# A hybrid decoder layer: first output group on four banks, gated pool products made in the gate stage, residual loaded by column group

**Profiler page.** One profiled execution on the slowest core, in us unless ns is written; L12 is line 12 of the kernel. 1 busy time (PEld: TensorE's weight loads), 2 busy tenths in 40 slices (PEclk: granted clock), 3 DMA queues, 4 the chain that ended last, 5 costly groups with the idle time before them and its releaser, 6 DMA issues.

```text
span 2196.6 us, 39210 instructions
## 1 busy us (share of the span) xinstructions
PE 2127.5 (97%) x14380; PEld 2010.2 (92%) x14380; DVE 1173.5 (53%) x1377; ACT 739.0 (34%) x893; POOL 390.3 (18%) x521
## 2 busy tenths in 40 slices
PE   7999999999999999999999999999998899999995
PEld 5888888899999999999989999899998799999995
DVE  3544454455555545666776666555557644444443
ACT  4433333332323233333322332233333333333332
POOL 0100000011110010235661112322224300000000
PEclk9999999999999999999999999999999999999998
DMA  6677777755545565566656756777778855544453
GB/s 186 181 204 208 210 205 208 220 158 145 153 142 142 161 190 169 172 197 184 208 167 179 206 179 209 224 236 225 230 219 283 256 152 150 153 150 148 149 153 109
DMA packets 339538, 407.47 MB, mean 186 GB/s; under 512 B 17340, under 2 KB 317692, under 8 KB 338520
## 3 DMA queue, kind: packets, MB, share of 16 engines
q1 hardware_dynamic: 297080, 296.62, 46.0%
q0 software_dynamic: 26208, 87.82, 12.8%
q10 hardware_dynamic: 16192, 22.29, 3.0%
HBM read 376.66 MB, written 34.13 MB: 187 GB/s over the span
## 4 chain that ended last, share of the span: by engine, by line
PE 93%; DVE 2%; DMA 2%; ACT 1%; issue 0%; POOLq 0%; ACTq 0%; POOL 0%; DVEq 0%; SPq 0%
PE bank L256 22%; PE bank L257 22%; PE bank L258 22%; PE bank L243 11%; PE bank L244 6%; PE wide L1082 2%; PE wide L679 1%; PE wide L1237 1%; DMA raw<-w_out 1%; PE wide L1250 1%; DVE lo L231 1%; PE wide L1267 1%; PE wide L656 1%; DMA raw<-w_in 1%; PE wide L553 1%
## 5 line engine op out<-in xcount | busy, mean ns | idle before, releaser
L256 PE MATMUL bank<-XX,hi 128*128 128x320 f32 x3392 | 1075.2, 317 | 22.8 <-DVE lo L231 11.2
L231 DVE TENSOR_TENSOR lo<-raw,hi 128x1024 fp32r<-128x1024 f32 (+1 forms) x552 | 707.6, 1286 | 701.9 <-ACT hi L227 701.3
L257 PE MATMUL bank<-XX,hi 128*128 128x320 f32 x3392 | 1052.6, 310 | 0.0
L258 PE MATMUL bank<-XX,lo 128*128 128x320 f32 x3392 | 1052.5, 310 | 0.0
L227 ACT ACTIVATE hi<-raw 128x1024 fp32r<-128x1024 f32 (+1 forms) x552 | 576.5, 1052 | 915.2 <-PE bank L258 554.4
L256 PEld LDWEIGHTS bank<-XX,hi 128*128 128x128 f32 x3392 | 640.5, 189 | 33.1 <-issue 15.3
L257 PEld LDWEIGHTS bank<-XX,hi 128*128 128x128 f32 x3392 | 640.8, 189 | 2.1
L258 PEld LDWEIGHTS bank<-XX,lo 128*128 128x128 f32 x3392 | 640.0, 189 | 0.0
L243 PE MATMUL bank<-XX,hi 128*128 128x512 f32 x1024 | 363.4, 400 | 0.0
L244 PE MATMUL bank<-XX,lo 128*128 128x256 f32 x1024 | 288.7, 282 | 0.0
L243 PEld LDWEIGHTS bank<-XX,hi 128*128 128x128 f32 x1024 | 193.3, 189 | 48.1
(11 more groups left out here) (235 smaller groups left out, 1323.7 us busy)
## 6 DMA issues: line engine op xcount, KB each, us to landing
raw<-w_in SPq DMA_DIRECT2D x416, 512.0 KB, 3.8
raw<-w_out SPq DMA_DIRECT2D x128, 512.0 KB, 3.7
deck<-cache_k POOLq DMA_DIRECT2D x64, 256.0 KB, 4.1
projT<-stg ACTq DMA_DIRECT2D x36, 320.0 KB, 2.9
keep<-cache_v POOLq DMA_DIRECT2D x40, 256.0 KB, 3.4
deck<-cache_v POOLq DMA_DIRECT2D x24, 256.0 KB, 3.2
xN<-x_prompt ACTq DMA_DIRECT2D x8, 512.0 KB, 10.5
ipg<-cache_idx_k POOLq DMA_DIRECT2D x64, 64.0 KB, 2.6
```

The lines of the kernel that those rows point to most:

```text
L231: nc.vector.tensor_tensor(lo[:, slot, :, 0:width], raw[:, slot, :, 0:width], hi[:, slot, :, 0:width].bitcast(F32), ALU.subtract).then_inc( ...
L256: nc.tensor.matmul(sums, wh, XH[:, k, :], start=first, stop=False)
L257: nc.tensor.matmul(sums, wh, XL[:, k, :], start=False, stop=False)
L258: mm = nc.tensor.matmul(sums, wl, XH[:, k, :], start=False, stop=last)
```

**Old kernel.**

| | us |
|---|---|
| time, median of 3 runs (2191.02 to 2195.86) | 2191.25 |
| profiled execution, its own time | 2198.32 |
| its span | 2196.6 |
| PE busy | 2127.5 (97%) |
| DVE busy | 1173.5 (53%) |
| ACT busy | 739.0 (34%) |
| POOL busy | 390.3 (18%) |

**Task.**

```python
h = rmsnorm(x) @ w_in          # columns: q | k | v | g_a | idx_q | idx_w | idx_k | u | g_b
o_a = sparse_attention(q, k, v, idx_q, idx_w, idx_k)      # 2048 channels, 16 heads
o_b = (window_mean(u) - u) @ w_pool[group] * pool_scale    # 2048 channels, 4 groups
mix = concat([o_a * silu(g_a), o_b * silu(g_b)])          # 4096 channels
y   = rmsnorm(x + mix @ w_out) * final_g
```

**Modification.**

- `out`, first quad: its 16 chunks go on four banks, the k-tiles of the pool branch (0 to 3 of each half's 8 chunk positions) for both halves first, then those of attention. The last half-quad of `ga` reads k in the rotated order, so that the k-tiles that the pool groups overwrite are free first.
- The pool output `obuf` is multiplied with the gate by VectorE inside `gb`, and the product goes to `projT`; `mixT` with its stores and loads is gone, and so are GpSimd's products of the four pool groups.
- The first half's gate is made one to two chunks later, behind the splits of those chunks, and ScalarE stores it three chunks later; the last gate of `ga` is made inside `out`'s first quad, at chunks 2 to 4.
- Mixing: groups 0 and 1 at chunks 13 and 14 of `ga`'s last quad, 2 and 3 at chunks 0 and 1 of `out`, 4 to 7 at chunks 6 to 9. All loads of the groups are issued by GpSimd.
- The sample queries (`qS`) are loaded from ScalarE's queue at the start of `ga`, not by GpSimd after the first pages of `cache_v`.
- The residual is loaded by 512-column groups, one ahead of each output quad, not whole.

```diff
-    mixT = dram("mixT", (POOLW // P, P, N))
...
+        def chunk_at(name, j, first=False, last=False):
+            if name == "out" and first:
+                return j // 4 % 2, j % 4 + j // CH * 4, KT // 2
+            half = j // CH
+            return half, j % CH, KT // 2 if name == "out" or (name == "ga" and last and half) else 0
+        def chunk_src(name, q, place):
             w, col = segs[name][:2]
-            return w_rows[w][:, KK * (j % CH) if name != "out" else (KK * (j % CH) + KT // 2) % KT:, :][
-                :, 0:KK, ds(q * (4 * P) + (col + (j // CH) * 2 * P), 2 * P)]
+            half, pos, rot = place
+            return w_rows[w][:, (KK * pos + rot) % KT:, :][:, 0:KK, ds(q * (4 * P) + (col + half * 2 * P), 2 * P)]
...
+            peeled = name == "out"
+            if peeled:
+                quad(0, True)
+            with sp.Fori(int(peeled), n - 1) as q:
+                quad(q)
+            quad(n - 1, False, True)
...
-            rot = KT // 2 if name == "out" else 0
             for j in range(QC):
-                half = j // CH
-                if j % CH == 0:
+                half, pos, rot = chunk_at(name, j, first, last)
+                if pos == 0:
                     pe.wait_ge(evac[half], q + (quad0 + half))
                 if before:
                     before(pe, j)
-                at_ = (pe, q * QC + (c0 + j), (c0 + j) % SLOTS, j % CH, (2 * half, 2 * half + 1))
+                at_ = (pe, q * QC + (c0 + j), (c0 + j) % SLOTS, pos, (2 * half, 2 * half + 1))
...
+                if gate and j == CH + 2:
+                    gate_store(act, name, q, 0, gate)
+                if gate and j == QC - 1 and not open_end:
+                    gate_store(act, name, q, 1, gate)
+        def gate_store(act, name, q, half, gate):
+            _, _, gated, steps, _ = gate
+            act.wait_ge(gated, q * (2 * steps) + (half + 1) * steps)
+            act.dma_start(tiles(projT, q * 4 + (segs[name][5] + 2 * half), 2), stg[half][:]).then_inc(stored[half], 16)
+        def gate_open(dve, q, half, gate):
+            ex, exped, gated, steps, _ = gate
+            n = q * (2 * steps) + half * steps
+            dve.wait_ge(exped, q * 2 + (half + 1))
+            nc.vector.tensor_scalar(ex, ex, 1.0, None, ALU.add).then_inc(gated, 1)
+            dve.wait_ge(gated, n + 1)
+            nc.vector.reciprocal(ex, ex).then_inc(gated, 1)
+        def gate_close(dve, q, half, gate):
+            ex, _, gated, steps, branch = gate
+            n = q * (2 * steps) + half * steps
+            dve.wait_ge(gated, n + 2)
+            nc.vector.tensor_tensor(stg[half][:], stg[half][:], ex, ALU.mult).then_inc(gated, 1)
+            if branch:
+                out_, ready = branch
+                dve.wait_ge(gated, n + 3)
+                dve.wait_ge(ready, q * 4 + (2 * half + 2))
+                nc.vector.tensor_tensor(stg[half][:], stg[half][:], out_[:, 2 * half:2 * half + 2, :],
+                                        ALU.mult).then_inc(gated, 1)
...
+            ends = {chunk_at(name, j, first)[0]: j for j in range(QC)}
             for j in range(QC):
                 k = j + AHEAD_SPLIT
                 if not (last and k >= QC):
                     lo_chunk(dve, q * QC + (c0 + k), (c0 + k) % SLOTS)
-                if j % CH == CH - 1:
-                    half = j // CH
+                if j in ends.values():
+                    half = chunk_at(name, j, first)[0]
...
-                if gate and j % CH == CH - 1:
-                    ex, exped, gated = gate
-                    n = q * 6 + 3 * half
-                    dve.wait_ge(exped, q * 2 + (half + 1))
-                    nc.vector.tensor_scalar(ex, ex, 1.0, None, ALU.add).then_inc(gated, 1)
-                    dve.wait_ge(gated, n + 1)
-                    nc.vector.reciprocal(ex, ex).then_inc(gated, 1)
-                    dve.wait_ge(gated, n + 2)
-                    nc.vector.tensor_tensor(stg[half][:], stg[half][:], ex, ALU.mult).then_inc(gated, 1)
+                if gate and j == CH:
+                    gate_open(dve, q, 0, gate)
+                if gate and j == CH + 1:
+                    gate_close(dve, q, 0, gate)
+                if gate and j == QC - 1 and not open_end:
+                    gate_open(dve, q, 1, gate)
+                    gate_close(dve, q, 1, gate)
...
-                    group_store(q)
...
-                act_segment(act, "gb", act_weave(1), gate=(gex, exped_b, gated_b))
+                act_segment(act, "gb", act_weave(1), gate=(gex, exped_b, gated_b, 4, (obuf, w_ev)))
...
-            STEPS = len(spots) // 2
-            om = [spots[2 * (m % STEPS)] for m in range(MIX)]
-            gm = [spots[2 * (m % STEPS) + 1] for m in range(MIX)]
-            UP_FRONT = 3
...
-            def load_mix(eng, m):
+            def load_mix(pool, m):
                 if m < HALF:
-                    eng.dma_start(om[m], tiles(mixT, 4 * m, 4)).then_inc(f_in[m], 16)
-                    eng.dma_start(gm[m], tiles(projT, T_GB + 4 * m, 4)).then_inc(f_in[m], 16)
+                    pool.dma_start(om[m], tiles(projT, T_GB + 4 * m, 4)).then_inc(f_in[m], 16)
                 else:
                     k = 4 * (m - HALF)
                     for half in range(2):
-                        eng.wait_ge(stored[half], 16 * (segs["ga"][4] + m - HALF + 1))
-                    eng.dma_start(om[m][:, :, 0:T_P], tiles(oT, k, 4)[:, :, 0:T_P]).then_inc(f_in[m], 16)
-                    eng.dma_start(gm[m], tiles(projT, T_GA + k, 4)).then_inc(f_in[m], 16)
+                        pool.wait_ge(stored[half], 16 * (segs["ga"][4] + m - HALF + 1))
+                    pool.dma_start(om[m][:, :, 0:T_P], tiles(oT, k, 4)[:, :, 0:T_P]).then_inc(f_in[m], 16)
+                    pool.dma_start(gm[m], tiles(projT, T_GA + k, 4)).then_inc(f_in[m], 16)
             def gate_branch(pool, m):
                 pool.wait_ge(f_in[m], 32)
-                if m < HALF:
-                    ins = nc.gpsimd.tensor_tensor(om[m], om[m], gm[m], ALU.mult)
-                else:
-                    k = 4 * (m - HALF)
-                    nc.gpsimd.tensor_tensor(om[m][:, :, 0:T_P], om[m][:, :, 0:T_P], gm[m][:, :, 0:T_P], ALU.mult)
-                    ins = nc.gpsimd.tensor_tensor(om[m][:, :, T_P:N], qS[:, k:k + 4, :], gm[m][:, :, T_P:N], ALU.mult)
+                k = 4 * (m - HALF)
+                nc.gpsimd.tensor_tensor(om[m][:, :, 0:T_P], om[m][:, :, 0:T_P], gm[m][:, :, 0:T_P], ALU.mult)
+                ins = nc.gpsimd.tensor_tensor(om[m][:, :, T_P:N], qS[:, k:k + 4, :], gm[m][:, :, T_P:N], ALU.mult)
...
-                act.wait_ge(f_mul, m + 1)
+                if m < HALF:
+                    act.wait_ge(f_in[m], 16)
+                else:
+                    act.wait_ge(f_mul, m - HALF + 1)
+                act.wait_ge(chunk_used, segs["out"][3] - CH + m + 1)
                 nc.scalar.activation(XH[:, k0:k0 + 4, :], om[m], ACT.Copy).then_inc(f_hi, 1)
...
+                    if j in (13, 14):
+                        mix(eng, j - 13)
                 return last_weave
-            def first_mix(act):
-                act.wait_ge(chunk_used, segs["out"][3])
-                act_mix(act, 0)
-            def mix_weave(mix):
+            def mix_weave(mix, gating):
                 def weave(eng, q, j):
-                    if j < MIX - UP_FRONT:
-                        mix(eng, UP_FRONT + j)
+                    if j < 2:
+                        mix(eng, j + 2)
+                    gating(eng, j)
+                    if 6 <= j < 10:
+                        mix(eng, j - 2)
                 return weave
+            def act_gating(act, j):
+                if j == 4:
+                    gate_store(act, "ga", NQ - 1, 1, gate)
+            def dve_gating(dve, j):
+                if j == 2:
+                    gate_open(dve, NQ - 1, 1, gate)
+                if j == 3:
+                    gate_close(dve, NQ - 1, 1, gate)
...
-                        dve.wait_ge(f_x, 48)
+                        dve.wait_ge(f_x, q * 48 + 48)
...
-                sp.wait_ge(a_st, 16 * H)
-                sp.wait_ge(e_pv, NB_S)
-                sp.wait_ge(f_in[2], 32)
-                for m in range(HALF, MIX):
-                    if m >= STEPS:
-                        sp.wait_ge(f_lo, m - STEPS + 1)
-                    load_mix(sp, m)
                 load_segment(sp, "out")
...
-                pool.wait_ge(gated_b, 6 * NG)
-                pool.dma_start(qS, projT[T_Q:T_Q + H, :, T_P:N].rearrange("h p n -> p h n")).then_inc(e_in, 16)
...
-                pool.wait_ge(w_st, 16 * NG)
+                for half in range(2):
+                    pool.wait_ge(stored[half], 16 * segs["ga"][4])
                 pool.wait_ge(e_kt, NB_S * PAGES)
                 pool.wait_ge(e_kn, NB_S * 2)
-                for m in range(2):
+                for m in range(HALF):
                     load_mix(pool, m)
-                for m in range(2):
```

(129 more changed lines are left out.)

3 lines of the change are left out of this document (removed).

**Predicted.** TensorE, busy for 97% of the span, sets the end, so only its waits and slow clock can be won. 27 us of waits + 7 of clock - 6 of new waits = 28 us less, 2163 us, range 2155 to 2176.

**Effect.** Run time went down by 1.4%.

The changed kernel takes 2161.11 us (median of 4 runs, 2157.46 to 2164.82) against 2191.59 us for the kernel before on the same chip: ratio 0.9857, 95% interval 0.9832 to 0.9881, so 30.5 us less by the medians. Its profiled execution took 2157.46 us, with a span of 2155.7 us.

A forecast was written before the change was run, and what follows sets the result against it.

The forecast's parts named there:

- three places: Where `out` begins, where `ga` begins and in `gb`: TensorE's waits there, together 27 us, were to go.
- The first output quad: Where `out` begins: waits of 2.8 us for the first mixed group and 8.8 us for XX go.
- The residual: Where `out` begins: 6.0 us wait for a split, from weights queued behind the whole residual, goes with column-group loads.
- the three waits at the start of `out`: Where `out` begins: 2.8 us for the first mixed group, 8.8 us for XX, 6.0 us for a split; 17.6 us gone.
- The queries: Where `ga` begins: 5.2 us wait for the sample queries should cost nearly nothing once ScalarE issues the load.
- The gate behind the splits: In `gb`: one split came 4.4 us late behind a gate; the gate now follows the splits, removing that wait.
- The clock: Over the three places: an estimated 7 us back from TensorE's granted clock, 3.6 us of slow clock where `out` begins.
- The new waits: First quad of `out`: last gate's chain late for chunk 11 and VectorE slowed; 6 us of new waits, clock included.

**Why the prediction was right, and which of its terms were off.**

The forecast was 2163 us, 28 us less; the kernel takes 2161.11 us, 30.5 us less. The main cause: TensorE, busy for 97% of the span, stood waiting for 27 us at three places and ran at half clock after them; the change takes 23 us of waits and some 11 us of slow clock away, new waits already counted. The largest single part, 12 to 14 us, comes from the first output quad: on four banks it takes the pool half of k first, so that every attention group is wanted four chunks later. In the traces the stretch from the end of the gate stage `ga` to the end of the first output quad went from 89.6 to 69.1 us, `ga` from 306.5 to 298.6 and `gb` from 268.1 to 263.2; the rest of `out` took 395.2 and 395.3 us.

**The first output quad: the largest single part, confirmed.** The prediction said that the waits of 8.8 and 2.8 us for mixed rows of k would go, since the pool groups are ready early and attention is wanted only eight chunks into the quad (four later than on two banks). The 2.8 us went, and of the 8.8 us 1.6 stayed. With only the residual, the query load and the gate moved, both waits stayed (8.8 and 2.8 us), that stretch took 81.7 us, and the kernel 2172.46 us. So the two parts left out, pool products in the gate stage and the pool half of k first on four banks, are worth 81.7 - 69.1 = 12.6 us there, 11.4 us by the medians; the three small parts together gave 17.1 us. The order is needed for it: with all of the change but the four banks, the stretch took 83.4 us and the kernel 2173.52 us. That is no better than with neither of the two (81.7 and 2172.46 us), so the pool products made in the gate stage, with the early groups and the late last gate that go with them, win nothing there on two banks. Four banks with the pool products still on GpSimd were not tried.

The reason is a deadline and not a faster chain. With two banks or four, the last attention group's final step starts at 1704.57 or 1704.60 us, some 38 or 39 us after `ga`. A chunk takes TensorE 3.5 us: on two banks this group is wanted at chunk 7, about 25 us of work in; on four at chunk 11, about 39 us in. The first attention group has the same shift, from chunk 4 to chunk 8. On two banks TensorE waited 6.0 us for the first group and 5.4 us for the last, on four 1.4 us for the last and none for the first, though VectorE mixed the first one at 1686.08 on two banks and at 1690.47 on four.

**The residual: right for the old kernel, wrong as a part that adds.** The prediction counted 6.0 us for a weight chunk queued behind the whole residual. Alone in the old kernel, loading the residual by column groups gave 7.6 us (2181.94 us). But with the whole load put back into the changed kernel the time was 2160.40 us, no more than with it by groups, and TensorE waited for no split. So the step that took the three waits at the start of `out` for separate terms failed. In the old order VectorE was behind when the residual began: it split chunks as fast as they came, used up those loaded ahead, and then stood idle for 16.28 us. In the new order it keeps one split for each 3.5 us that TensorE takes, and chunks loaded ahead are still there; the idle time was 10.53 us, which three split chunks in hand cover. Either is enough to remove this wait: the load by groups in the old order, or the new order with the whole load. What in the new order does it is read from these timelines. The loads of the attention groups also left SyncE's queue, ahead of the weights, and no run tells the two apart.

**The queries: size and reason right, but shared with another part.** The prediction booked the 5.2 us wait at the start of `ga` as gone once ScalarE issues the load. The wait went, and `ga` lost 7.9 us in all. With the load moved and the pool products still made and stored by GpSimd, `ga` was 8.0 us shorter, so the move wins all of it without them (the gate's place, moved in that run too, changes `ga` by 0.1 us in the changed kernel). But with the load back on GpSimd's queue in the changed kernel only 3.8 us returned (wait 2.6 us; 2165.33 us in all): there the load is issued about 2 us sooner, with the store of the pool products gone from that queue. This wait, too, is touched by two parts whose gains do not add.

**The gate behind the splits: over-counted.** The prediction booked the 4.4 us that TensorE waited for a split late behind a gate. That wait went, but a new one of 2.1 us stands in the same stretch, for a head's scores: VectorE makes them among the steps of the gate. `gb` went from 268.1 to 263.2 us, clock included. Half of this can be chance: the same code of `gb` took 265.8 us in another execution of the old order, and 264.7 us in one of the new. Gates put back to their old place cost nothing in the median (2161.24 us) and 1.0 to 2.9 us of `gb`.

**The clock: under-counted.** The estimate was 7 us back. Whole executions, before and after (span, mean granted clock):

```profile
core 0: 2196.6 us, clock 0.989
```

```profile
core 0: 2155.7 us, clock 0.994
```

1 - 0.989 of 2196.6 us is 24.2 us, 1 - 0.994 of 2155.7 us is 12.9 us, so some 11 us came back where 7 were booked (the clock is given to three digits, 1 us of rounding on each side). Before, TensorE ran at half clock, busy all the time, behind each of the three waits; one stretch behind each:

```profile
1140.00:1142.00 2.00, 2.00 (x9) 2.00 (x8) 1.97 (x4) 0.00 (x0) 1.35 (x3) 0.50 0.69 168
1396.00:1400.00 4.00, 4.00 (x18) 0.33 (x10) 0.24 (x1) 0.00 (x0) 0.78 (x2) 0.50 1.00 354
1750.00:1752.00 2.00, 2.00 (x10) 2.00 (x9) 1.62 (x3) 1.54 (x2) 0.00 (x0) 0.50 0.87 251
```

Over longer stretches the granted clock was 0.87 in 1140:1160, 0.91 in 1380:1420 and 0.94 in 1690:1750; after, it is 1.00 in stretches around all three places. Slow stretches stay near the start (0.94 in 60:90) and at the end (0.84 in the last 66 us), the same in both.

**The new waits: over-counted.** 6 us were set against the chain of the last gate and the crowded first quad. TensorE waits 1.6 us there: the last attention group, stored, loaded, multiplied and mixed inside the quad, was ready just past its need. With 2.1 us in `gb` and 1.3 us in short waits of the score products of `ga`, 5 us of such waits stand in the whole trace, of which 1.6 where the prediction put 6.

So the sum is closer than its terms. Waits less new waits were put at 21 us and measured 23, the clock at 7 and measured 11; the traces' stages give 33.3 us and the medians 30.5, with an interval of 26 to 37 us. That the forecast of 28 came within 2.5 us of the medians is in part luck.

**What to carry to other kernels.**

When a stage needs two sets of inputs and one comes late, order the work so that everything that can be done with the early set, over all free accumulators, comes first: the late chain need not be faster, only its deadline later. Before adding up waits, ask whether two removals cure the same one: here a large load that held back the weights cost TensorE 6.0 us in one order of work and nothing in the other, and undoing a part in the new kernel and doing it alone in the old one show different halves of that. Count the half-clock time after each wait with the wait; here what was won was 23 us (43.1 us of waits in the whole trace before, 20.1 after) and 11 us.

**What the runs showed of the hardware.**

VectorE's split takes 1.22 us alone and 3.42 us while GpSimd multiplies; its mixing step 1.49 and 2.03 us. From the timeline of the changed kernel, VectorE and GpSimd, and last the same reciprocal in `gb`:

```profile
1674.27 2.03 DVE L1431 TENSOR_TENSOR XX<-deck,XX 128x1280 fp32r<-128x1280 f32 x1
1674.91 3.64 POOL L1388 TENSOR_TENSOR deck<-deck 128x1024 f32<-128x1024 f32 x1
1676.22 3.41 DVE L240 TENSOR_TENSOR lo<-raw,hi 128x1024 fp32r<-128x1024 f32 x1
1678.51 1.72 POOL L1389 TENSOR_TENSOR deck<-keep,deck 128x256 f32<-128x256 f32 x1
1679.55 1.03 DVE L324 TENSOR_SCALAR gexE<-gexE 128x640 f32<-128x640 f32 x1
1680.19 2.66 POOL L1388 TENSOR_TENSOR deck<-deck 128x1024 f32<-128x1024 f32 x1
1680.62 4.15 DVE L326 RECIPROCAL gexE<-gexE 128x640 f32<-128x640 f32 x1
...
1360.96 4.15 DVE L326 RECIPROCAL keep<-keep 128x640 f32<-128x640 f32 x1
```

The reciprocal took 4.15 us here, beside GpSimd's products, and 4.15 us in `gb` with GpSimd only issuing loads. The Trainium skill, "SBUF — State Buffer", section "Who interferes with whom", says that a VectorE instruction with two SBUF inputs contends with GpSimd's reads while one with a single input outside the two-port modes does not. The trace agrees on both.

The first stages, which the change does not touch, ran at two speeds from one execution to another. Groups of instructions in 90:850 (busy, mean ns), of the kernel before, of the changed kernel with the queries back on GpSimd, and in 90:842.4 of the changed one:

```profile
L243 PE MATMUL bank<-XX,hi 128*128 128x512 f32 x980 | 346.3, 399 | 0.0
```

```profile
L252 PE MATMUL bank<-XX,hi 128*128 128x512 f32 x980 | 346.3, 399 | 0.0
```

```profile
L252 PE MATMUL bank<-XX,hi 128*128 128x512 f32 x977 | 338.7, 394 | 0.0
```

With 399 ns the stage `u` begins at 854 to 856 us, with 394 ns at 848, at a granted clock of 1.00 in both. It explains 7.6 of the 10.4 us by which the difference of the two profiled spans (40.9 us) exceeds that of the medians (30.5). What sets it is open.

The same wait did not always bring the clock down. In the changed kernel and in the one with two banks, TensorE waits 2.1 us for the same head's scores in `gb`, and its busy time in 1130:1140 is 7.89 and 7.88 us. In 1140:1150 the granted clock is then 1.00 in the first and 0.84 in the second, in code that does not differ there, and `gb` takes 263.2 and 264.7 us. So a stage can differ by 1.5 us from one execution to another, and here nearly all of it is the clock.
